# Expert values of one token tile by indexed gather on GpSimd and sums on VectorE, the other three by dense products on TensorE

## The diff under test

Dense value products, gate matrix, weights and the loads of gates and activations now cover the first three token tiles (384 tokens, six pieces of 64). For the last tile, VectorE computes from each token's 128 picks the row of the value table and the place of the activation in HBM. GpSimd then issues 128 indirect DMAs that each fetch one value row per token (128 rows of 4 KB) into one of six slots in SBUF, and 128 that each fetch one activation per token (128 elements of 4 bytes). VectorE multiplies activations by gates in groups of eight, and adds each row times its weight to an accumulator in SBUF, one row for each step of the value stage, six steps behind. Several semaphores are merged under common names, the last activations are stored four steps into the value stage, and the end takes the gathered tile first.

```diff
+GT_TILE = NT - 1
+ND = NT - 1
+DW = ND * P
+NU = DW // 64
+NG8 = 8 * NU
+PICKS = PH * TOPK
+SLOTS = 6
+BEHIND = 6
...
+        ROWS = A[:, 26 * DW:26 * DW + SLOTS * D].rearrange("p (r n) -> p r n", r=SLOTS)
+        ACC = X[:, GT_TILE, :]
...
+        act_list = acts_kept.rearrange("e p (t o) -> (e p t) o", o=1)
+        ENDS = [GT_TILE] + list(range(ND))
...
         @block.gpsimd
-            pool.wait_ge(sem("list_stored"), NT)
-            for n in range(64):
+            pool.wait_ge(sem("list_stored"), ND)
+            pool.wait_ge(sem("picks_listed"), 1)
+            for n in range(NG8):
...
+            def pick_row(u):
+                wait(pool, "rows_summed", u - SLOTS + 1)
+                pool.indirect_dma_start(out=ROWS[:, u % SLOTS, :], out_offset=None, in_=dr["peer_v"],
+                                        in_offset=bass.IndirectOffsetOnAxis(ap=V_AT[:, u:u + 1], axis=0))\
+                    .then_inc(sem(f"row_picked{u % SLOTS}"), 16)
+            def pick_acts(b):
+                wait(pool, "rows_summed", 8 * (b - 2) + 1)
+                for u in range(8 * b, 8 * b + 8):
+                    pool.indirect_dma_start(out=AG[:, u:u + 1], out_offset=None, in_=act_list,
+                                            in_offset=bass.IndirectOffsetOnAxis(ap=A_AT[:, u:u + 1], axis=0))\
+                        .then_inc(sem(f"acts_picked{b % 2}"), 16)
+            for r in range(2):
+                pool.wait_ge(sem(f"gates_written{r}"), 16 * NU // 2)
+            for u in range(SLOTS):
+                pick_row(u)
             pool.wait_ge(sem("chunk_used"), FIRST["v"])
             pool.dma_start(X3, dr["x3"]).then_inc(sem("x3_back"), 16)
             for r in range(4):
                 pool.wait_ge(sem(f"acts_kept{r}"), 16 * (P // 4))
+            pick_acts(0)
             pool.dma_start(ROW[:, :], dr["final_w"].partition_broadcast(P)).then_inc(sem("row_landed"), 16)
+            pick_acts(1)
+            for u in range(SLOTS, PICKS):
+                pick_row(u)
+                if u % 8 == 7 and u // 8 + 2 < PICKS // 8:
+                    pick_acts(u // 8 + 2)
...
         @block.scalar
-                act.dma_start(G4[:, j % 2], gm.rearrange("u p i t -> p u i t")[:, :, 4 * j:4 * j + 4, :])
-                act.dma_start(AC[:, j % 2], acts_kept.rearrange("e p t -> p e t")[:, 4 * j:4 * j + 4, :])
+                act.dma_start(G4[:, j % 2], gm.rearrange("u p i t -> p u i t")[:, 0:NU, 4 * j:4 * j + 4, :])
+                act.dma_start(AC[:, j % 2], acts_kept.rearrange("e p t -> p e t")[:, 4 * j:4 * j + 4, 0:DW])
...
         @block.vector
+                    link(nc.vector.scalar_tensor_tensor(EXPERT, n2, float(P), n1, ALU.mult, ALU.add))
+                    nc.vector.scalar_tensor_tensor(A_AT, EXPERT, float(S), con("token").to_broadcast([P, PICKS]),
+                                                   ALU.mult, ALU.add)
+                    nc.vector.scalar_tensor_tensor(V_AT, n1, float(P), n2, ALU.mult, ALU.add)\
+                        .then_inc(sem("picks_listed"), 1)
...
-                nc.vector.tensor_tensor(WF[:, v % 2, :].rearrange("p (u t) -> p u t", u=8),
+                nc.vector.tensor_tensor(WF[:, v % 2, :].rearrange("p (u t) -> p u t", u=NU),
...
+            def sum_row(u):
+                if u % 8 == 0:
+                    b = u // 8
+                    us = slice(u, u + 8)
+                    dve.wait_ge(sem(f"acts_picked{b % 2}"), 16 * 8 * (b // 2 + 1))
+                    link(nc.vector.tensor_tensor(PW[:, us], AG[:, us], GW[:, us], ALU.mult))
+                dve.wait_ge(sem(f"row_picked{u % SLOTS}"), 16 * (u // SLOTS + 1))
+                if u == 0:
+                    ins = nc.vector.tensor_scalar(ACC, ROWS[:, 0, :], PW[:, 0:1], None, ALU.mult)
+                else:
+                    dve.wait_ge(sem("rows_summed"), u)
+                    ins = nc.vector.scalar_tensor_tensor(ACC, ROWS[:, u % SLOTS, :], PW[:, u:u + 1], ACC, ALU.mult, ALU.add)
+                ins.then_inc(sem("rows_summed"), 1)
...
             for v in range(P):
                 low_of_next()
                 weights(v)
+                if v >= BEHIND:
+                    sum_row(v - BEHIND)
+            for u in range(P - BEHIND, P):
+                sum_row(u)
...
         @block.tensor
             for v in range(P - RING):
                 pe.wait_ge(sem("low_done"), c0 + QU + v + 1)
                 pe.wait_ge(sem("w_low"), v + 1)
-                for t in range(NT):
+                for t in range(ND):
                     for h in range(2):
                         last = gather(v, t, h)
                 last.then_inc(sem("chunk_used"), 1)
```

More of the change, by code:

```diff
@@ L109, in constants @@
     cols["four"] = (i[:, None] // 32 == np.arange(4)[None, :]).astype(f)
+    cols["token"] = (GT_TILE * P + i[:, None]).astype(f)
     small = cols
@@ L124 @@
 CONST_COLS = [("ident", P), ("mean", P), ("eps", 1), ("cos", NT * DK), ("sin", NT * DK), ("ccos", DK), ("csin", DK),
-              ("causal", P), ("cmp_ok", NT * 32), ("cmp_no", NT * 32), ("iota", P), ("four", 4)]
+              ("causal", P), ("cmp_ok", NT * 32), ("cmp_no", NT * 32), ("iota", P), ("four", 4), ("token", 1)]
 PARAM_COLS = [("nmp", 8), ("nfp", 8), ("n1", 8), ("n2", 8), ("gn", 4), ("bada", 48), ("c", 8), ("lb0", 4),
@@ L638, in build @@
         ACTED = [GATE[:, 0, 0:512], GATE[:, 0, 512:1024], ROW[:, 0:512], ROW[:, 512:1024]]
[L639 to L642, removed]
+        G4 = A[:, 0:8 * DW].rearrange("p (r u i t) -> p r u i t", r=2, u=NU, i=4)
+        AC = A[:, 8 * DW:16 * DW].rearrange("p (r i t) -> p r i t", r=2, i=4)
+        WGHr = over("A", "WGH", 16 * DW, 4 * DW, F32R).rearrange("p (r t) -> p r t", r=4)
+        WGLr = over("A", "WGL", 20 * DW, 4 * DW, F32R).rearrange("p (r t) -> p r t", r=4)
         WGH = WGHr.bitcast(F32)
-        WF = A[:, 12288:13312].rearrange("p (r t) -> p r t", r=2)
+        WF = A[:, 24 * DW:26 * DW].rearrange("p (r t) -> p r t", r=2)
+        ROWS = A[:, 26 * DW:26 * DW + SLOTS * D].rearrange("p (r n) -> p r n", r=SLOTS)
+        assert 26 * DW + SLOTS * D <= 16384
+        ACC = X[:, GT_TILE, :]
+        GW = A[:, 20480:20608]
+        V_AT = over("A", "V_AT", 20608, PICKS, U32)
+        A_AT = over("A", "A_AT", 20736, PICKS, U32)
+        AG = A[:, 20864:20992]
+        PW = A[:, 20992:21120]
+        EXPERT = A[:, 21120:21248]
         X3 = R1.rearrange("p (t n) -> p t n", t=NT)
@@ L708, in _ @@
                 load((c0 + QU + v, 0, 0), peer_v[v])
-                if v < 7:
+                if v < 3:
                     keep_acts(P - 7 + v)
-            for t in range(NT):
-                sp.wait_ge(sem("out_ready"), t + 1 if t < NT - 1 else NT + 1)
-                w = D if t < NT - 1 else 512
+                if v == 3:
+                    for k in range(P - 4, P):
+                        keep_acts(k)
+            for i, t in enumerate(ENDS):
+                sp.wait_ge(sem("out_ready"), i + 1 if i < NT - 1 else NT + 1)
+                w = D if i < NT - 1 else 512
                 sp.dma_start(dr["out"][t * P:(t + 1) * P, 0:w], X[:, t, 0:w]).then_inc(sem("out_landed"), 16)
@@ L884, in _ @@
                 if s == 19:
[L885 to L888, removed]
+                    act.wait_ge(sem("late_shifted"), 1)
+                    nc.scalar.activation(E4, E4, ACT.Exp).then_inc(sem("late_exp"), 1)
+                    act.wait_ge(sem("late_shifted"), 2)
+                    nc.scalar.activation(lbt[:, 4:12], lbt[:, 4:12], ACT.Exp).then_inc(sem("late_exp"), 1)
                 if s in (24, 26):
@@ L1091, in _ @@
                         nc.scalar.activation(BV[:, t % 2], BV[:, t % 2], ACT.Exp).then_inc(sem("best_exp"), 1)
-                    if p == LOWS_LISTED[t] - 2:
+                    if t < ND and p == LOWS_LISTED[t] - 2:
                         act.wait_ge(sem("list_turned"), t + 1)
                         nc.scalar.activation(LST[t], PS[:, 4, 0:3 * P].rearrange("p (l t) -> p l t", l=3), ACT.Copy)                            .then_inc(sem("list_stored"), 1)
-                for n in range(64):
+                for n in range(NG8):
                     if before_gates(n) == p + 1:
@@ L1117, in _ @@
             nc.scalar.preload_act_table(ACT.Sqrt)
-            for t in range(NT):
-                if t < NT - 1:
-                    act.wait_ge(sem("rows_added"), 3 * NT + t + 1)
+            for i, t in enumerate(ENDS):
+                if i < NT - 1:
+                    act.wait_ge(sem("rows_added"), 3 * NT + i + 1)
                     nc.scalar.activation(JUNK, X[:, t, :], ACT.Square, accum_out=sumsq[:, t:t + 1])\
@@ L1236, in _ @@
                             last = nc.vector.tensor_copy(HID[:, f, g], src.unsqueeze(1).to_broadcast([P, 4, 32]))
-                    last.then_inc(sem("hid_stored"), 1)
+                    last.then_inc(sem("mlp_kept"), 1)
                 if s == 9:
-                    dve.wait_ge(sem("kc_ready"), 1)
+                    dve.wait_ge(sem("mlp_made"), 2)
```

(84 more changed lines are left out.)

61 lines of the change are left out of this document (29 added, 32 removed).

## The program it belongs to

```python
def block(xb):                       # 128 tokens at a time
    q = (xb @ w_query).reshape(T, PEER_HEADS, 2, PEER_HALF)
    s = jnp.einsum('thpk,hpnk->thpn', q, sub_keys)
    top_s, top_i = lax.top_k(s, PEER_TOPK)
    cand_s = top_s[:, :, 0, :, None] + top_s[:, :, 1, None, :]
    cand_i = top_i[:, :, 0, :, None] * PEER_NKEYS + top_i[:, :, 1, None, :]
    best_s, best_pos = lax.top_k(cand_s.reshape(T, PEER_HEADS, PEER_TOPK * PEER_TOPK), PEER_TOPK)
    idx = jnp.take_along_axis(..., best_pos, axis=-1)
    gate = jax.nn.softmax(best_s, axis=-1)
    u = expert_u[idx]
    v = expert_v[idx]
    act = gelu(jnp.einsum('td,thkd->thk', xb, u))
    return jnp.einsum('thk,thkd->td', gate * act, v)
```

## Baseline

| | |
|---|---|
| time, median of 3 | 2773.88 us (2772.92 to 2775.36) |
| span of the profiled execution | 2779.2 us |
| TensorE busy (matmul) | 2712.2 us, 98% |
| VectorE busy | 1507.9 us, 54% |
| ScalarE busy | 1079.4 us, 39% |
| GpSimd busy | 201.4 us, 7% |
| DMA | 392.11 MB, mean 141 GB/s |
| chain that ended last | PE 93%, DVE 3%, ACT 2%, issue 1% |
| gate matrices made | from 1608 to 1979 us of the span |
| value stage | from about 2072 to 2755 us of the span |

### One profiled run, no edit

The page is one execution under the profiler, slowest core; times in us unless marked ns, Lnnn a source line. Parts: engine busy times, 40 slices in busy tenths (PEclk is TensorE's granted clock), DMA queues, the critical chain, the costliest instruction groups (busy, mean ns, idle before and its releaser), DMA issues.

```text
span 2779.2 us, 33387 instructions
## 1 busy us (share of the span) xinstructions
PE 2712.2 (98%) x13009; PEld 2250.0 (81%) x13009; DVE 1507.9 (54%) x2489; ACT 1079.4 (39%) x1485; POOL 201.4 (7%) x123
## 2 busy tenths in 40 slices
PE   7989998999999998999999999999999999999998
PEld 6877677888887887788888888888888888888887
DVE  4354654655534675577676565656324444444445
ACT  4353453533325435433333355555433333333333
POOL 0020000000000000000111233333000000000000
PEclk9996999999999999999999999999999999999999
DMA  5222343233332221333444444545565665556652
GB/s 196 78 91 76 99 129 96 87 98 94 95 103 79 90 70 53 125 93 116 145 143 146 133 179 161 218 161 213 195 234 193 197 203 192 189 184 199 204 193 92
DMA packets 148654, 392.11 MB, mean 141 GB/s; under 512 B 10961, under 2 KB 44769, under 8 KB 146977
## 3 DMA queue, kind: packets, MB, share of 16 engines
q1 hardware_dynamic: 94896, 276.96, 30.9%
q10 hardware_dynamic: 51904, 102.77, 10.6%
q0 software_dynamic: 1712, 10.44, 1.0%
HBM read 318.82 MB, written 71.30 MB: 140 GB/s over the span
## 4 chain that ended last, share of the span: by engine, by line
PE 93%; DVE 3%; ACT 2%; issue 1%; DMA 0%; POOL 0%; DVEq 0%; SPq 0%; ACTq 0%
PE PS L263 27%; PE PS L264 27%; PE PS L265 27%; PE PS L2084 4%; PE PS L1847 1%; PE PS L1984 1%; PE PS L1931 1%; PE PS L1918 1%; DVE WL L258 1%; PE PS L407 1%; PE PS L2062 1%; DMA RAW<-in_w_in 0%; PE PS L1889 0%; PE PS L413 0%; PE PS L1850 0%
## 5 line engine op out<-in xcount | busy, mean ns | idle before, releaser
L258 DVE TENSOR_TENSOR WL<-RAW,WH 128x1024 fp32r<-128x1024 f32 x462 | 594.7, 1289 | 788.8 <-ACT WH L252 741.9
L263 PE MATMUL PS<-HH,WH 128*128 128x512 f32 x1696 | 668.5, 394 | 8.8 <-DVE HL L424 7.1
L264 PE MATMUL PS<-HL,WH 128*128 128x512 f32 x1696 | 660.9, 390 | 0.0
L265 PE MATMUL PS<-HH,WL 128*128 128x512 f32 x1696 | 660.8, 390 | 0.0
L252 ACT ACTIVATE WH<-RAW 128x1024 fp32r<-128x1024 f32 x462 | 486.2, 1053 | 441.0 <-PE PS L265 424.3
L263 PE MATMUL PS<-WH,WGH 128*128 128x512 f32 x1024 | 398.6, 389 | 2.9 <-DVE WGL L1661 2.2
L265 PE MATMUL PS<-WH,WGL 128*128 128x512 f32 x1024 | 398.4, 389 | 0.0
L264 PE MATMUL PS<-WL,WGH 128*128 128x512 f32 x1024 | 398.3, 389 | 0.0
L263 PEld LDWEIGHTS PS<-HH,WH 128*128 128x128 f32 x1696 | 318.8, 188 | 79.2 <-DVE HL L424 10.3
L265 PEld LDWEIGHTS PS<-HH,WL 128*128 128x128 f32 x1696 | 318.6, 188 | 66.5
L264 PEld LDWEIGHTS PS<-HL,WH 128*128 128x128 f32 x1696 | 319.0, 188 | 62.7
(11 more groups left out here) (329 smaller groups left out, 2956.1 us busy)
## 6 DMA issues: line engine op xcount, KB each, us to landing
RAW<-in_peer_u SPq DMA_DIRECT2D x128, 512.0 KB, 3.6
RAW<-in_peer_v SPq DMA_DIRECT2D x128, 512.0 KB, 4.2
gate_matrices<-A ACTq DMA_DIRECT2D x8, 4096.0 KB, 13.5
A<-gate_matrices ACTq DMA_DIRECT2D x32, 1024.0 KB, 8.1
A<-acts ACTq DMA_DIRECT2D x32, 1024.0 KB, 11.7
RAW<-in_w_ada SPq DMA_DIRECT2D x48, 512.0 KB, 3.8
RAW<-in_ffn_up SPq DMA_DIRECT2D x44, 512.0 KB, 3.5
acts<-GATE SPq DMA_DIRECT2D x64, 256.0 KB, 2.7
```

Source lines behind the costliest of these rows:

```text
L258: nc.vector.tensor_tensor(WLr[:, slot(c), 0:w], RAW[:, slot(c), 0:w], WH[:, slot(c), 0:w], ALU.subtract).then_inc(sem("low_done"), 1)
L263: nc.tensor.matmul(out, L[0], R[0], start=first, stop=False)
L264: nc.tensor.matmul(out, L[0], R[1], start=False, stop=False)
L265: return nc.tensor.matmul(out, L[1], R[0], start=False, stop=last)
```

## A guess before measuring

TensorE was taken to bound the kernel before, with PE, VectorE and DMA nearly level after. Saving 131 us in the value stage and 30 in the gate stage gave 2774 - 161 = 2613 us, range 2572 to 2690.

## Timing with the edit

Run time went down by 4.7%.

The changed kernel takes 2642.1 us (median of 4, 2639.0 to 2651.49) against 2774.62 us (also of 4): ratio 0.9528, 95% interval 0.9507 to 0.955, so it is 132 us faster.

The account below looks back on a forecast made before the run.

Parts of the forecast that it names:

- Removal: Value stage and gate matrices: a quarter of TensorE's matmuls goes, freeing 174 us and 30 us on the path.
- floor of 2570 us: Whole kernel: about 2774 - 204 us if only the removed TensorE work counted.
- The gate part: Gate stage: a quarter of the 1024 gate-matrix matmuls, which hold TensorE for 121.9 us, goes, saving 30 us.
- The value stage of before: Value stage before the change: 128 chunks of 24 matmuls, 5.42 us each, 694 us in all.
- VectorE's round: Value stage, per chunk: multiply-add, low split, two weight operations and the wait for ScalarE, about 4.2 us.
- Indexed gathers: GpSimd, two per chunk: each two or three times a plain gather's 0.567 us, which fits in 4.1 us.
- The forecast's way to a slower kernel: GpSimd: if an indexed gather of 128 rows takes 3 us, 256 make 768 us; kernel near 2820 us; slower at 0.10.
- the value stage, 563 us: Value stage after the change: 128 chunks at the forecast pace, 131 us saved.
- 4.4 us per chunk: Value stage: PE, VectorE and DMA all near 4.1 to 4.2 us, coupled by a ring of four slots.
- 1.44 million bytes: DMA per chunk: dense rows, gates, activations and gathered rows, taking 3.8 to 4.2 us plus the four-byte gathers.
- The six sums left over hide under the last matmuls: End of the value stage: VectorE's six remaining sums were to add no time.
- 161 us: Whole kernel: total forecast saving, 131 us in the value stage and 30 in the gate stage.

## Review

### Why the direction and the range held, and which steps missed

**Main cause, shown.** The kernel got faster because TensorE, which set the pace, lost a quarter of its matmuls in the value stage and in the gate matrices. With all but the first six row gathers left out and the sums cut to 8 columns (the last tile's result is then not computed) it took 2583.1 us, 192 us below the 2775 us of before, with TensorE full at a clock of 1.00. The gathers and sums gave 59 us of that back, so that 132 us were left. Of the 59 us, 51 came from one place: loads of activations that landed after they were needed. With a third buffer for the groups of gates and activations, and every gather and sum in place, the kernel took 2590.7 us instead of 2642.1.

**Removal.** The forecast took a chunk from 24 matmuls to 18 and a quarter off the gate products, 204 us together, and a floor of 2570 us. The kernel without row gathers and wide sums took 2583 us, 13 us above that floor; 6 of the 13 lie behind the last matmul, as told below. The gate part was forecast at 30 us; the stages up to the value stage became 29.1 us shorter. The value stage of before was put at 694 us and is 699.4, from 2072.5 to 2771.9 us of the span.

**VectorE's round.** The forecast added up the lengths of VectorE's instructions for one chunk and the wait between them to 4.2 us; the timeline of the changed kernel shows the round in the distance of two sums that no late load parts:

```profile
2234.56 1.28 DVE L1738 SCALAR_TENSOR_TENSOR X<-A,X 128x1024 f32<-128x1024 f32 x1
...
2238.51 1.28 DVE L1738 SCALAR_TENSOR_TENSOR X<-A,X 128x1024 f32<-128x1024 f32 x1
```

That is 3.95 us, as in the trace each instruction starts some 0.1 us before the one ahead of it ends. It is just under TensorE's 4.06, so VectorE alone does not bound the stage: with the row gathers left out and the sums kept the kernel took 2589.3 us. The sum was priced at 1.284 us and measured 1.285.

**Indexed gathers.** "Two or three times" a plain issue of 0.567 us was forecast, for two per chunk; the row gathers held GpSimd for 1.46 us in the mean and the activation gathers for 1.21, 2.1 to 2.6 times. Together that is 2.7 us per chunk of about 4.6, and GpSimd sat idle beside it, waiting for freed slots. Part of that length was VectorE's work: with the sums 8 columns wide the row gathers took 1.06 us in the mean. The forecast's way to a slower kernel, 3 us for a gather, was twice the measured size.

**The step that was mis-sized: the value stage, 563 us, measured 584.6.** The forecast gave 4.4 us per chunk, 0.34 above TensorE's rate, as three engines near the same rate, coupled by a ring, would lose a little everywhere. No row stood behind the 0.34, and the loss was not spread. In most chunks TensorE ran at its rate, and seven times VectorE stood for 5.4 to 9.4 us (56.2 us in all) because a group of activations had not landed. With two buffers such a load had a lead of about 15 us; beside the gathers it took 12.2 us in the median and up to 24.4, without the row gathers 9.3 and at most 10.3. Before the change the same loads, then of 1 MB, took about as long in the median, but none came late (2080 to 2700 us):

```profile
DMA to landing us min/median/max: 10.3/11.7/13.6
```

Four chunks then took 21.7 us, and by the trace each such load had a lead of some 20 us. So the change lengthened the slowest loads and, by speeding up the stage, shortened their lead. The forecast compared rates, bytes per chunk against bytes per microsecond, and not the time a single load takes against its lead. On rates it would even have come out well: with three buffers the engines moved 354 GB/s at a share of 0.99 and TensorE was full. (Of its terms, 0.38 MB of gates and 0.38 of activations per chunk are twice too much, as a group of four chunks loads 768 KB of each; its total of 1.44 million bytes is right.) That the time fell into the range all the same does not speak for the 4.4 us: the range reached up to 2690 us.

**What makes a load late: a burst, by the trace.** GpSimd issues its activation gathers eight at a time, and no row meanwhile. The slots that come free are then filled one after another, here from 2200.0 to 2206.6 us, just as the loads of a group are issued (2202 us):

```profile
2198.35 1.32 POOL L822 DMA_INDIRECT A<-acts,A_AT  x1 [0.30 <-issue]
2199.97 0.95 POOL L814 DMA_INDIRECT A<-in_peer_v,V_AT  x1 [0.30 <-issue]
...
2205.32 1.30 POOL L814 DMA_INDIRECT A<-in_peer_v,V_AT  x1 [0.30 <-issue]
```

From 2204 to 2222 us the DMA engines then stood at a share of 0.98 to 1.04, and nearly idle from 2224:

```profile
2210.00:2212.00 2.00, 2.00 (x11) 1.65 (x10) 1.63 (x3) 1.36 (x2) 0.10 (x1) 1.00 1.04 416
2224.00:2226.00 2.00, 0.00 (x0) 0.00 (x0) 0.56 (x1) 0.48 (x1) 1.42 (x2) 0.77 0.12 38
```

Each of the seven late loads had six row gathers issued between 4 us before and 8 us after it, every other load from the fourth group on had one to four. No run changed the order in which GpSimd issues, so that a more even order would remove the waits is not shown.

ScalarE's loads of activations landed in 9.3 us in the median without GpSimd's row gathers, and in 12.2 us beside them. The Trainium skill, "DMA: Bandwidth & Descriptors", section "Issuing engines are not separate DMA queues", says that transfers started by the scalar, sync and gpsimd engines all run on the same 16 DMA engines and interleave, and the trace agrees.

**Why a late load reached TensorE.** With the sums narrowed to 8 columns and all gathers kept, VectorE waited 51.4 us for such loads and TensorE only 17.9; at full width it was 56.2 and 42.3. With a round of 3.95 us against 4.06 VectorE wins back 0.1 us of lead per chunk; before the change it had waited 335 us for ScalarE in the same stage, which was its slack. The forecast priced the sum by its duration alone and had no term for the slack that it takes away.

**The slow clock behind most waits.** The value stage of the changed kernel is 55.6 us longer than that without gathers and wide sums (584.6 against 529.0), but TensorE's waits differ by only 38.1 us (42.3 against 4.2). After a wait of 3.8 us, 12 matmuls ran 0.43 us apart instead of 0.23, 2.5 us lost; the granted clock was 0.50, the lower of its two levels (1.2 GHz), from 2226 to 2228 us. By the timeline eight of the ten waits were followed by such a stretch, of 7 to 12 matmuls, two (of 2.6 and 2.3 us) by none: 16.7 us lost in all, against 1.5 in the kernel without gathers and wide sums. That is 15 of the other 17.5 us. The forecast had no term for it.

**"The six sums left over hide under the last matmuls": they did not.** From the last matmul to the end it was 7.3 us before and is 18.6 us now. VectorE works almost without a break from the last chunk's weights through the six sums and the ends of four tiles, so what is put ahead of the ends shows in full: 20.7 us with wide sums and no row gathers, 13.3 with neither. The rest of the rise, from 7.3 to 13.3 us, is what the last matmuls no longer cover. From VectorE's last weight operation to the end it was 26.1 us before and is 26.5 with neither (33.9 in the changed kernel); the last matmul ended 18.8 us after that operation began before, and 13.2 with neither, as the last four chunks, which run tile by tile, have 72 matmuls instead of 96. So the matmuls taken out there saved nothing: behind the last weights VectorE's chain decides.

The sum of the misses, by the two profiled executions: the value stage saved 114.8 us and not 131, the end cost 11.3 and not 0, the gate part 29.1 for 30; 3.1 us lie ahead of the change. That is the way from 161 us to 129.5.

### What to carry to other kernels

When work moves off the engine that sets the pace, compare not only rates but times: a double-buffered load that has a lead of 15 us is safe when it lands in at most 10 us and not when its slowest take 24, whatever the median and although the engines could carry the bytes; here one more buffer was worth 51 us. A faster stage shortens the lead of its loads too (from 20 to 15 us). An engine whose new round just fits the pace has lost the slack that hid late data, so a filled round and a longer landing time cost far more together (59 us) than each alone (6 and 21). Work left over after the last step of a pipelined stage, on an engine that also does the end, shows in full.

### What the runs showed of the hardware

- One indirect DMA of 128 rows of 4 KB held GpSimd for 0.94 us at best and 1.46 us in the mean; one of 128 elements of 4 bytes for 0.95 at best and 1.21 in the mean. At best the bytes made no difference; both have 128 indices, so how the cost goes with their number is not shown.
- VectorE's work lengthens these issues: with the sums cut from 1024 to 8 columns a row gather held GpSimd for 1.06 us in the mean, and while VectorE stood still (2217.4 to 2224.9 us) five activation gathers in a row took 0.95 to 0.96 us each. The row gathers of the kernel with narrow sums, whole span:

```profile
L814 POOL DMA_INDIRECT A<-in_peer_v,V_AT x128 | 135.6, 1059 | 248.2 <-DVE X L1738 198.7
```

- Two hardware queues and GpSimd's gathers together moved 354 to 356 GB/s over windows of 100 us at a share of 0.99, above the 347 GB/s at 0.92 of the kernel's start, with gathered rows of 4 KB as over a third of the bytes.
- The other way round no cost shows: VectorE's sum had the same duration beside GpSimd's indirect DMAs (1.285 us) as the same form had before without them (1.284).
